# Differential attention: query blocks in alternating order, sum banks emptied by one copy

## The diff under test

Within a head the query blocks come as 15, 0, 14, 1, ... 8, 7. A block's bank is emptied by one copy into SBUF, both maps and their sums at once; reciprocals, the difference and the sum of squares are worked out once per four blocks, the squares by an accumulating instruction. The division of the first map's sum is taken out of the difference and multiplied into the sum of squares twice and into the root once, on GpSimd. The root has a step of its own, one later, and the output product one later; the value matmuls follow the exponentials by four steps instead of three. There are 9 instead of 10 buffers for the exponentials. Four finished blocks are no longer neighbours, so their transpose is two DMAs of 256 columns; the merge stage takes its token blocks of 512 as 0, 3, 1, 2 for the first output chunk. Changes of names, counts and addresses are left out below.

```diff
+        QBS = [x for i in range(8) for x in (NT - 1 - i, i)]
+
+        def slot_of(qb):
+
+            j = min(qb, NT - 1 - qb) // 2
+            return qb - 2 * j if qb < 8 else 2 + qb - (NT - 2 - 2 * j)
+
         def steps_d(h):
-            units = [(qb, kt) for qb in range(NT) for kt in [qb] + list(range(qb))]
+            units = [(qb, kt) for qb in QBS for kt in [qb] + list(range(qb))]
             return [(h, units[i:i + 4]) for i in range(0, len(units), 4)]
 
         STM = [x for h in range(8) for x in steps_m(h)]
         STD = [x for h in range(8) for x in steps_d(h)]
         PER_SEQ = len(STM) + len(STD)
-        LAG = 3
+        LAG, LAG_D = 3, 4
...
-            sums, odns = {}, {}
+            sums, roots, odns = {}, {}, {}
             rounds = []
-            for i in range(n + LAG + 6):
-                met = i - LAG if LAG <= i < n + LAG else None
+            for i in range(n + LAG_D + 6):
+                met = i - LAG_D if LAG_D <= i < n + LAG_D else None
                 ended = []
                 if met is not None:
                     h, units = STD[met]
-                    ended = [h * NT + qb for qb, kt in units if last_of_block(qb, kt)]
+                    ended = [h * NT + QBS.index(qb) for qb, kt in units if last_of_block(qb, kt)]
                 for b in ended:
                     if b % 4 == 3:
                         sums[i + 1] = b // 4
-                        odns[i + 3] = b // 4
+                        roots[i + 2] = b // 4
+                        odns[i + 4] = b // 4
                 mask = i - 1 if 1 <= i <= n and masked_d(STD[i - 1]) else None
-                rounds.append((i if i < n else None, met, ended, halves.get(i), mask, sums.get(i), odns.get(i)))
+                rounds.append((i if i < n else None, met, ended, halves.get(i), mask, sums.get(i), roots.get(i),
+                               odns.get(i)))
             return rounds
 
+        TBS = [(0, 3, 1, 2)] + [(0, 1, 2, 3)] * 7
...
-                    p = pt[k % 10]
+                    p = pt[k % 9]
                     for u, (qb, kt) in enumerate(units):
-                        n = h * NT + qb
+                        n = h * NT + QBS.index(qb)
...
-                    for tb in range(NB):
+                    for tb in TBS[j]:
                         cs = slice(tb * 512, (tb + 1) * 512)
                         for n, (wx, src, nk) in enumerate(((wga, hT, 8), (wgb, hT, 8), (wod, odT, 8), (wom, omT, 4))):
-                            if n == 2 and j == 0:
-                                turned_d(e, s, 28 + tb)
-                                if tb == 0:
-                                    turned_d(e, s, 27)
+                            if n == 2 and j == 0 and tb < 2:
+                                turned_d(e, s, 28 + 2 * tb)
+                                turned_d(e, s, 29 + 2 * tb)
...
-                        p = pt[kd % 10]
-                        if kd >= 10:
-                            e.wait_ge(a_av, a0 + STEP_AV[kd - 10])
+                        p = pt[kd % 9]
+                        if kd >= 9:
+                            e.wait_ge(a_av, a0 + STEP_AV[kd - 9])
...
                 def block(n):
-                    g, i = n // 4, n % 4
+                    g, i = n // 4, slot_of(QBS[n % NT])
                     a = 4 + n % 3
-                    rc = rcs[:, 2 * i:2 * i + 2]
                     e.wait_ge(a_av, s * AV_PER_SEQ + BLOCK_AV[n])
-                    chain(e.reciprocal(out=rc, in_=accd(a)[:, :, 128]))
-                    chain(e.tensor_scalar(out=om2[:], in0=accd(a)[:, 1, 0:128], scalar1=rc[:, 1:2], scalar2=neglam,
-                                          op0=ALU.mult, op1=ALU.mult))
-                    if i == 0:
+                    if n % 4 == 0:
                         e.wait_ge(f_out, s * 32 + max(g - 1, 0))
-                    e.scalar_tensor_tensor(out=odf[g % 2][:, i, :], in0=accd(a)[:, 0, 0:128], scalar=rc[:, 0:1],
-                                           in1=om2[:], op0=ALU.mult, op1=ALU.add).then_inc(back[a], 1)
+                    if n == 0:
+                        for qt in range(4):
+                            turned_m(e, s, 7, qt)
+                    e.tensor_copy(out=odf[g % 2][:, i], in_=accd(a)).then_inc(back[a], 1)
 
                 def block_sum(g):
                     c = 4 * (g % 4)
+                    o = odf[g % 2]
                     gone(("acc", s, "d", 4 * g + 3))
-                    if g == 0:
-                        for qt in range(4):
-                            turned_m(e, s, 7, qt)
-                    chain(e.tensor_tensor(out=osq[:], in0=odf[g % 2][:], in1=odf[g % 2][:], op=ALU.mult))
-                    e.tensor_reduce(out=fstat[:, c:c + 4], in_=osq[:], axis=AX.X, op=ALU.add).then_inc(f_var, 1)
+                    chain(e.reciprocal(out=orc[:], in_=o[:, :, :, 128]))
+                    chain(e.scalar_tensor_tensor(out=otr[:], in0=o[:, :, 0, 128], scalar=neglam, in1=orc[:, :, 1],
+                                                 op0=ALU.mult, op1=ALU.mult))
+                    for i in range(4):
+                        ins = e.scalar_tensor_tensor(out=o[:, i, 0, 0:128], in0=o[:, i, 1, 0:128], scalar=otr[:, i:i + 1],
+                                                     in1=o[:, i, 0, 0:128], op0=ALU.mult, op1=ALU.add)
+                    chain(ins)
+                    for i in range(4):
+                        ins = e.scalar_tensor_tensor(out=o[:, i, 1, 0:128], in0=o[:, i, 0, 0:128],
+                                                     scalar=orc[:, i, 0:1], in1=o[:, i, 0, 0:128], op0=ALU.mult,
+                                                     op1=ALU.mult, accum_out=osq[:, i:i + 1])
+                    chain(ins)
+                    e.tensor_scalar(out=fstat[:, 48 + c:52 + c], in0=orc[:, :, 0], scalar1=1.0, scalar2=None, op0=ALU.mult)
+                    e.tensor_tensor(out=fstat[:, c:c + 4], in0=osq[:], in1=orc[:, :, 0], op=ALU.mult).then_inc(f_var, 1)
 
                 def block_out(g):
                     c = 4 * (g % 4)
@@ -1210,12 +1228,12 @@
                     if g >= 2:
                         turned_d(e, s, g - 2)
                     for i in range(4):
-                        ins = e.scalar_tensor_tensor(out=odn[g % 2][:, i, :], in0=odf[g % 2][:, i, :],
+                        ins = e.scalar_tensor_tensor(out=odn[g % 2][:, i, :], in0=odf[g % 2][:, i, 0, 0:128],
                                                      scalar=fstat[:, 32 + c + i:33 + c + i], in1=gsub[:], op0=ALU.mult,
                                                      op1=ALU.mult)
                     ins.then_inc(f_out, 1)
...
@@ -1375,8 +1393,12 @@
                                 op0=ALU.mult, op1=ALU.add).then_inc(ps, 1)
                 own += 1
                 e.wait_ge(ps, own)
+                e.tensor_tensor(out=fstat[:, 16 + c:20 + c], in0=fstat[:, 16 + c:20 + c],
+                                in1=mhalf[:].broadcast_to([128, 4]), op=ALU.pow).then_inc(ps, 1)
+                own += 1
+                e.wait_ge(ps, own)
                 e.tensor_tensor(out=fstat[:, 32 + c:36 + c], in0=fstat[:, 16 + c:20 + c],
-                                in1=mhalf[:].broadcast_to([128, 4]), op=ALU.pow).then_inc(f_rs, 1)
+                                in1=fstat[:, 48 + c:52 + c], op=ALU.mult).then_inc(f_rs, 1)
...
                             e.memset(v[64:128, :, u, 0:64], 0.0).then_inc(z_md, 1)
                         e.wait_ge(z_md, s * NMASK_D[-1] + NMASK_D[mask])
-                    if sum_ is not None:
-                        block_rstd(s, sum_)
-                        e.wait_ge(f_rs, s * 32 + sum_ + 1)
-                        if sum_ == 18:
+                    if root is not None:
+                        block_rstd(s, root)
+                        e.wait_ge(f_rs, s * 32 + root + 1)
...
             def turn_d(s, g):
                 e.wait_ge(f_out, s * 32 + g + 1)
-                qs = slice((g % 4) * 512, (g % 4) * 512 + 512)
-                e.dma_start_transpose(out=odT[:, g // 4, qs].rearrange("p (i q) -> p i q", i=4),
-                                      in_=odn[g % 2][:].rearrange("p i d -> p (i d)")).then_inc(d_od[g % 2], 16)
+                j = g % 4
+                for i, q0 in enumerate((256 * j, 256 * (7 - j))):
+                    e.dma_start_transpose(out=odT[:, g // 4, q0:q0 + 256].rearrange("p (i q) -> p i q", i=2),
+                                          in_=odn[g % 2][:, 2 * i:2 * i + 2, :].rearrange("p i d -> p (i d)")
+                                          ).then_inc(d_od[g % 2], 16)
...
                 filled(("c", s, 0, 0, 0))
+                turned_d(e, s, 31)
```

(37 more changed lines are left out.)

## What the kernel has to compute

```python
def block(i):                                   # 128 queries
    s0 = i * Q_BLOCK
    mask = chunk_mask(s0, seq)                  # key chunk <= query chunk, chunks of 64
    a1 = masked_softmax(einsum('bhqd,bhkd->bhqk', qb1, k1) * scale, mask)
    a2 = masked_softmax(einsum('bhqd,bhkd->bhqk', qb2, k2) * scale, mask)
    w = (a1 - lam * a2).astype(v.dtype)
    return einsum('bhqk,bhkd->bhqd', w, v)
od = rmsnorm(od, diff_subln[i]) * (1.0 - lam_init)      # over the 128 values of a head
```

## The kernel as it stood

| | |
|---|---|
| median of 3 runs | 3035.5 us (3032.56 to 3397.01) |
| profiled execution | 3032.42 us, its span 3029.8 us on the slowest core (3012.7 to 3029.8 over the cores) |
| granted TensorE clock, mean per core | 0.972 to 0.981 of full speed |
| busy share: PE, PEld, DVE, ACT, POOL | 93%, 54%, 45%, 41%, 19% |
| chain that ended last: PE, DVE, issue, DMA | 78%, 8%, 5%, 3% |
| matmuls of exponentials with values (L703) | 7% of the chain |
| differential stages, sequence 1 and 2 | near 390 to 720 us and 1910 to 2230 us of the span |

### Its profile

One profiled execution on the slowest core, in us unless ns is written; L12 is line 12 of the kernel. 1 busy time (PEld: TensorE's weight loads), 2 busy tenths in 40 slices (PEclk: granted clock), 3 DMA queues, 4 the chain that ended last, 5 costly groups with the idle time before them and its releaser, 6 DMA issues.

```text
span 3029.8 us, 63797 instructions; the slowest of 8 cores (3012.7 to 3029.8 us)
## 1 busy us (share of the span) xinstructions
PE 2804.2 (93%) x22962; PEld 1629.0 (54%) x23248; DVE 1368.1 (45%) x2878; ACT 1255.1 (41%) x1705; POOL 576.8 (19%) x1010
## 2 busy tenths in 40 slices
PE   5899988889999999999978998888899999999998
PEld 3345556665444448448443555566654444584583
DVE  4755356565336221222776553565643362212237
ACT  4266567885223110220462656777842231102114
POOL 4600021221102110111365001112111021001113
PEclk9999999999999999999998999998899999999999
DMA  8342441312434875686654234313123357846952
GB/s 180 77 98 60 76 54 42 44 40 43 37 41 114 104 93 67 89 103 89 161 148 105 77 73 67 45 42 54 29 42 37 45 135 88 103 62 86 118 83 112
DMA packets 348643, 239.66 MB, mean 79 GB/s; under 512 B 151602, under 2 KB 321714, under 8 KB 348340
## 3 DMA queue, kind: packets, MB, share of 16 engines
q0 software_dynamic: 230240, 113.00, 30.8%
q1 hardware_dynamic: 118100, 122.57, 15.8%
HBM read 290.84 MB, written 33.55 MB: 107 GB/s over the span
## 4 chain that ended last, share of the span: by engine, by line
PE 78%; DVE 8%; issue 5%; DMA 3%; ACT 2%; POOL 2%; SPq 1%; DVEq 0%; ACTq 0%; POOLq 0%
PE ps L482 59%; PE ps L703 7%; PE ps L678 4%; PE ps L630 3%; PE ps L652 2%; ACT pt L928 1%; DVE om L1191 1%; PE ps L547 1%; DVE osq L1204 1%; PE ps L604 1%; POOL fstat L1378 1%; DVE odn L1213 1%; PE ps L526 1%; DMA xsA<-x 1%; DMA omT<-omn 1%
## 5 line engine op out<-in xcount | busy, mean ns | idle before, releaser
L482 PE MATMUL ps<-h2T,wslot 128*128 128x512 bf16 x2756 | 606.3, 379 | 3.2
L935 ACT ACTIVATE pt<-ps 128x1024 bf16<-128x1024 f32 x544 | 516.8, 1044 | 153.3 <-PE ps L678 152.0
L482 PEld LDWEIGHTS ps<-h2T,wslot 128*128 128x128 bf16 x2816 | 275.0, 98 | 329.0
L703 PE MATMUL ps<-V,pt 128*128 128x129 bf16 x4352 | 366.5, 229 | 77.6 <-POOL pt L1501 44.4
L482 PE MATMUL ps<-hT,wslot 128*128 128x512 bf16 x1744 | 406.4, 379 | 2.6
L975 ACT ACTIVATE sg<-ps 128x512 f32<-128x512 f32 x176 | 105.1, 597 | 634.9 <-PE ps L482 634.9
L928 ACT ACTIVATE pt<-ps 128x1024 bf16<-128x1024 f32 (+1 forms) x320 | 271.2, 894 | 183.2 <-PE ps L630 139.0
L703 PEld LDWEIGHTS ps<-V,pt 128*128 128x128 bf16 x4352 | 264.8, 101 | 145.0 <-issue 97.3
L1268 DVE TENSOR_TENSOR hid<-ps,sg 128x512 bf16<-128x512 f32 x176 | 121.6, 691 | 416.4 <-PE ps L482 416.4
L482 PE MATMUL ps<-wslot,hid 128*128 128x256 bf16 x2816 | 308.1, 273 | 0.0
L482 PEld LDWEIGHTS ps<-wslot,hid 128*128 128x128 bf16 x2816 | 275.6, 98 | 32.7
(11 more groups left out here) (146 smaller groups left out, 3290.9 us busy)
## 6 DMA issues: line engine op xcount, KB each, us to landing
wslot<-w_ffn_gate POOLq DMA_DIRECT2D x44, 512.0 KB, 8.1
wslot<-w_ffn_up POOLq DMA_DIRECT2D x44, 512.0 KB, 10.8
wslot<-w_ffn_down POOLq DMA_DIRECT2D x16, 1408.0 KB, 13.4
xsA<-x SPq DMA_DIRECT2D x32, 512.0 KB, 11.8
xsD<-x SPq DMA_DIRECT2D x32, 512.0 KB, 3.9
y<-ys SPq DMA_DIRECT2D x32, 512.0 KB, 2.6
scr<-stg SPq DMA_DIRECT2D x24, 512.0 KB, 3.0
rtab<-rope_tabs SPq DMA_DIRECT2D x32, 256.0 KB, 5.3
```

The costliest lines, as they stand in the source:

```text
L482: ins = e.matmul(out, lhsT=lh, rhs=rh, start=i == 0, stop=i == n - 1)
L703: ins = e.matmul(accd(a)[:, m, :], lhsT=p[:, c0:c0 + 128], rhs=Vd[h // 4][:, kt, h % 4, 0:129], start=kt == qb and m == 0, stop=True, skip ...
L935: e.activation(out=p[:], in_=pair(r), func=AF.Exp, scale=SC_D).then_inc(back[r], 1)
```

## A guess before measuring

TensorE was taken to bound the differential attention, with 77 us of waits for masks and banks; 55 us of them gained, 3035.5 - 55 = 2980.5 us, predicted as 2980 us, between 2955 and 3025 in 8 of 10 cases.

## Measured

Faster: a run takes 2.9% less time than it did.

The kernel now takes 2946.7 us where it took 3034.0 us: a ratio of 0.9711 (95% interval 0.9686 to 0.9735), 87 us less.

The account below looks back on a forecast made before the run.

Parts of the forecast that it names:

- The bound: Differential attention: TensorE sets the pace, busy 569 of 650 us, with 77 us of waits for masks and sum banks.
- holding back 22 us: Differential stages: only 55 of 77 us of waits gained, as ScalarE comes close behind and the start awaits latent-attention transposes.
- the sum: Whole kernel: 55 us of removed waits taken off 3035.5 us gives 2980.5 us.
- the mask gets one more step of slack: Differential attention: GpSimd's mask of the exponentials, 44.4 us of TensorE waits, gets one more step; no separate gain given.
- Both waits were put down to the short blocks at the start of a head: Mask waits of 44.4 us and bank waits of 32.6 us come from short query blocks ending within a step or two.
- The copy was held to free the banks: Sum banks: held for one copy of 258 columns, estimated 0.42 us, instead of three operations near 0.95 us.
- VectorE's work per four blocks: Differential attention: VectorE's work stays about equal, 6.6 us before and 6.5 us after.
- The way in which the time was to end on the other side: VectorE idles for the root while finished banks wait: 10.8 us a group, 691 us instead of 650, kernel at 3076 us.

## Review

### Why the prediction was wrong

The kernel became 2.9% faster (ratio 0.9711, interval 0.9686 to 0.9735), 87 us, and 55 us had been forecast. The main cause of the outcome is two waits of TensorE in the differential attention that each had to be removed by a part of its own. The fourth step between the exponentials and the value matmuls removes the wait for the mask, the alternating order removes the wait for a sum bank, and with both gone the clock hardly falls any more (granted 0.97 and 0.99 in the two stages, 0.94 and 0.92 before). Of the change, the order alone gave 1.003 of the old time and the lag (with root and output one step later) alone 0.9867; both together, without the copy that empties the banks, gave 0.9721.

- The bound, TensorE with 77 us of waits for masks and banks in the two stages: right. On one core its idle time there fell by 53 us, from 89.1 to 35.8 us, where 55 us of gain had been taken. That the two agree is in part luck. One reason for holding back 22 us was that ScalarE's exponentials would come close behind TensorE; in the changed kernel TensorE waits 2.9 us in all for them. The other, the start of a stage behind the last transposes of the latent attention, showed once, with TensorE idle for 4.1 us. What stayed beside it is 15.2 us of waits for the mask, 8.8 of them in two places where GpSimd issues weight loads first, and smaller gaps.
- The step that failed is the sum, "3035.5 - 55 = 2980.5 us": it took only removed waits off the time and had no term for the clock. TensorE's busy time in the two stages fell from 583.0 to 553.4 us for the same matmuls, as the granted clock rose from 0.94 and 0.92 to 0.97 and 0.99. Those 30 us lie on the path, since TensorE sets the pace there. 53 + 30 = 83 of the 90 us by which that core's span fell. The other 7.5 us lie outside: the stretch between the two stages became 9.6 us shorter and the one ahead of the first 2.4 us longer, from causes that were not looked for. The missing term stood in the profile of before: the clock was 0.94 and 0.92 in these stages and 1.00 in the gated merge behind the first.
- That the clock follows the gaps was tested. With idle work on GpSimd ahead of one mask a head, 14 places in both sequences, the changed kernel was given back 50 us of TensorE's idle time; its busy time grew by another 22 us, and the ratio went from 0.9711 to 0.9931. The eight value matmuls of a step took 0.63 us before such a gap of 4.3 us, and 0.87 and then 1.05 us behind it. The Trainium skill, TensorE: Matmul & The Clock Gate, section "HAM oscillation — how this bites in real kernels", describes bursts of matmuls that start again at the lower clock after each stretch of idle time and pay for it every time. The trace agrees for most of the longer waits here: before the change the granted clock fell to 0.50 right behind a stretch of 2 us with 0.20 us of matmuls.
- That the mask gets one more step of slack was one sentence without a price, and it is the part without which nothing is gained: with three steps of lag and the rest of the change in place the ratio is 0.9973 (0.9945 to 1.0), with 79.7 us of waits for the mask.
- Both waits were put down to the short blocks at the start of a head, where several blocks end close together. For the banks this was right: the order alone took these waits from 32.6 us to none. For the masks it was wrong: spreading the blocks with a lag of three raised these waits from 44.4 to 94.6 us. The mask, a memset of 0.2 us, stands behind the root in GpSimd's queue, and the root waits for VectorE's sums: with the lag put back to three, in one place GpSimd stood 2.34 us, took 1.7 us for the root, then cleared the mask, and TensorE had waited 1.66 us. The kernel before has the same sequence: GpSimd stood 3.14 us, worked out the root, cleared the mask, and TensorE had waited 1.96 us. The Trainium skill, in the same page's section "Architectural detail: the array is 16× 32×32, not 1× 128×128", calls VectorE's queue strictly first in, first out, and GpSimd's so for each of its Q7 cores; the trace agrees, as the mask starts 0.18 us after the root's last operation.
- The copy was held to free the banks. Its duration was right (0.42 us forecast, 422 ns measured), its worth was nil: without it the ratio is 0.9721 (0.9679 to 0.9763). With the order 0 to 15 it costs: 0.9947 with it, 0.9867 without, and 57.5 against 44.3 us of waits for a bank. The copies of bunched short blocks queue behind the group's longer arithmetic (TensorE waits 2.1 to 3.0 us at 14 places), and the first copy of a stage waits for the last transposes of the latent attention (9.2 and 6.7 us).
- VectorE's work per four blocks, held to stay about equal, fell slightly: 397 to 372 us busy in both stages. It is not on the path.
- The way in which the time was to end on the other side (VectorE idle in one chain of arithmetic, root and output, with finished banks behind it) did not come about with the new order: 0.7 us of waits for a bank. With the order 0 to 15 banks did wait behind the group's arithmetic (57.5 us in all), but not behind the root: in the place looked at, VectorE began to empty them 0.2 us before the root began.

### What to carry to other kernels

When two waits alternate in one stage, price the removal of both together; each alone may gain little, as the other can grow in its place (here no gain and 1.3% alone, 2.8% together). Beside every wait of TensorE stands the clock: read the granted clock of the stage, and where it lies below that of a dense stage, add up to the busy time times the difference to what the wait is worth. Here that is 583 us times 0.07, an upper estimate of 41 us from the rows of before; 30 us came, as some waits stayed. A small job that others wait for (here a mask of 0.2 us) is best kept clear of an in-order queue that waits for another engine, or given enough steps of lead to outlast that wait.

### What the runs showed of the hardware

- Gaps of a few microseconds cost over 40% on top in this stage: 50 us of added idle time came with 22 us of added busy time. The length of one gap does not tell whether the clock falls: behind five gaps of 1.3 to 1.9 us in the two stages of the changed kernel it did not, and in the kernel before it fell behind 14 of the 20 gaps between 1.6 and 2.0 us.
- Issuing weight loads from GpSimd's queue holds that queue. In the changed kernel four loads of the merge stage are issued ahead of the last mask of the fifth head, and TensorE waits 4.23 us for that mask, behind which the clock falls as well; the kernel before has the same loads there and a wait of 2.73 us. From the timeline of the changed kernel, core 6:

```profile
581.59 1.87 POOL L1466 DMA_DIRECT2D wslot<-w_in  x2 [0.61 <-POOL fstat L1400]
...
585.12 0.20 POOL L1523 MEMSET pt<- 64x128 bf16 x1
...
585.58 1.02 PE L714 MATMUL ps<-V,pt 128*128 128x129 bf16 x8 [4.23 <-POOL pt L1523]
```

Moving these issues was not tried.

- An accumulating product on VectorE shows as two records, 349 ns and a read of the accumulator of 82 ns, which overlap the next product: the four products and reads of a group took 1.2 us.
